# Weighting an expert's rows out of PSUM and adding them by accumulating scatters into one zeroed buffer

### What does this kernel compute?

```python
def hier_moe(h, ...):                      # t: 512 x 1024
    grp_w, grp_idx = lax.top_k(softmax(t @ w_rg + b_rg), 1)
    e_w, e_idx = lax.top_k(softmax(in_grp), 2)
    e_w = e_w / jnp.sum(e_w, axis=-1, keepdims=True)
    combine = jnp.sum(one_hot(expert_id, 32) * (grp_w * e_w)[..., None], axis=1)
    y = jnp.zeros(t.shape, f32)
    for e in range(32):
        he = silu(t @ w_gate[e]) * (t @ w_up[e])
        y = y + combine[:, e:e + 1] * (he @ w_down[e])
    return y
...
x = x + hier_moe(rms_norm(x, norm2_g), ...)
return rms_norm(x, final_norm_g)
```

### What was edited?

The list has four columns in place of two, and the third holds the pick's weight. VectorE multiplies by it as it copies out of PSUM. `y_scratch` has one row for each token and is set to zero early in the kernel. The scatters add to it, and since two experts may add to one row, each scatter waits until the one before it has landed. The end reads four loads of 512 KB in place of eight, and adds once for each tile. The buffers `wts` and `lrow` move into other buffers, and all four tiles' weights are now worked out ahead of the list's scatters. (The loop for experts with more than 64 tokens changes likewise; the inputs here do not enter it.)

```diff
-        list_d = nc.dram_tensor("list_scratch", (NE * S, 2), F32, kind="Internal").ap()
-        y_d = nc.dram_tensor("y_scratch", (2 * S, D), F32, kind="Internal").ap()
+        list_d = nc.dram_tensor("list_scratch", (NE * S, 4), F32, kind="Internal").ap()
+        y_d = nc.dram_tensor("y_scratch", (S, D), F32, kind="Internal").ap()
...
+            sp.wait_ge(zero_ready, 1)
+            for b in range(T):
+                sp.dma_start(y_d[b * P:(b + 1) * P, :].rearrange("p (h n) -> p h n", h=2),
+                             yzero.unsqueeze(1).to_broadcast([P, 2, 512])).then_inc(y_zeroed, 16)
...
             for t in range(T):
-                for r in range(2):
-                    sp.dma_start(ypair[:, t, r], y_d[r * S + t * P:r * S + (t + 1) * P, :]).then_inc(pair_landed[t][r], 16)
+                sp.dma_start(ysum[:, t], y_d[t * P:(t + 1) * P, :]).then_inc(sum_landed[t], 16)
...
-                dve.tensor_copy(Y[:, e % 2], banks[4 + e % 2][:, :]).then_inc(y_ready, 1)
+                if e == 0:
+                    dve.wait_ge(idx_ready, 4)
+                dve.tensor_scalar(Y[:, e % 2], banks[4 + e % 2][:, :], wslot[:, e:e + 1], None, ALU.mult).then_inc(y_ready, 1)
...
             for t in range(T):
                 dve.wait_ge(x_back[t], 16)
-                dve.wait_ge(pair_landed[t][0], 16)
-                link(dve.scalar_tensor_tensor(X[:, t, :], ypair[:, t, 0], wts[:, t, 0:1], X[:, t, :], ALU.mult, ALU.add))
+                dve.wait_ge(sum_landed[t], 16)
+                dve.tensor_tensor(X[:, t, :], ysum[:, t], X[:, t, :], ALU.add).then_inc(x3_ready, 1)
                 if t >= 1:
                     mean_square(t - 1)
-                dve.wait_ge(pair_landed[t][1], 16)
-                dve.scalar_tensor_tensor(X[:, t, :], ypair[:, t, 1], wts[:, t, 1:2], X[:, t, :],
-                                         ALU.mult, ALU.add).then_inc(x3_ready, 1)
-                if t >= 1:
                     root(t - 1)
                     finish(t - 1)
...
             def scatter(e):
                 pool.wait_ge(y_ready, e + 1)
+                if e >= 1:
+                    pool.wait_ge(y_stored[(e - 1) % 2], 16 * ((e + 1) // 2))
                 pool.indirect_dma_start(y_rows, bass.IndirectOffsetOnAxis(ap=sidx[:, e:e + 1], axis=0),
-                                        Y[:, e % 2], None,
-                                        bounds_check=4 * S - 1, oob_is_err=False).then_inc(y_stored[e % 2], 16)
+                                        Y[:, e % 2], None, bounds_check=2 * S - 1, oob_is_err=False,
+                                        compute_op=ALU.add).then_inc(y_stored[e % 2], 16)
```

More of the change, by code:

```diff
@@ L58 @@
 EARLY, MIX_TURN = 3, 8
-OVB = S // BLOCK
+OVB = S // BLOCK - 1
 STACK, ONE_UP, SMALL = 65, 65 + NG + NE, 65 + NG + NE + BLOCK
@@ L269, in encoder_kernel @@
         ropet = sb("ropet", [P, 2, T, HALF])
-        wts = sb("wts", [P, T, 2])
         gidx = sb("gidx", [P, PAIRS], I32)
         rslot = sb("rslot", [P, PAIRS])
-        lrow = sb("lrow", [P, T, 2, 2])
         lf1 = sb("lf1", [P, P])
@@ L343, in encoder_kernel @@
         ri = sb("ri", [P, T * MH])
+        lrow = rs[:, :].rearrange("p (t r c) -> p t r c", t=T, r=2)
+        wts = lrow[:, :, :, 2]
+        wslot = nm[:, 0:NE]
         lfill = sb("lfill", [P, P])
@@ L373, in encoder_kernel @@
         oh = view(G, 2176, (T, 2, NE))
-        lst = G[0:NE, 2048:2304]
+        lst = G[0:NE, 2048:2560]
         lv = view(G, 4352, (3, NE))
@@ L380, in encoder_kernel @@
         ywide = EW[:, :].rearrange("p r w n -> p (r w n)")
-        ypair = view(ywide, 0, (T, 2, D))
+        ysum = view(ywide, 0, (T, D))
+        yzero = MIX[:, 3, 512:D]
         banks = [ctx.enter_context(nc.psum_tensor(f"bank{b}", [P, 512], F32)) for b in range(8)]
@@ L482, in encoder_kernel @@
         moe_done = sem("moe_done")
-        pair_landed = [[sem(f"pair_landed{t}_{r}") for r in range(2)] for t in range(T)]
+        zero_ready = sem("zero_ready")
+        y_zeroed = sem("y_zeroed")
+        weights_ready = sem("weights_ready")
+        sum_landed = [sem(f"sum_landed{t}") for t in range(T)]
         x_back = [sem(f"x_back{t}") for t in range(T)]
@@ L563, in _ @@
             sp.wait_ge(fill_ready, 1)
-            for i in range(2):
+            for i in range(4):
                 sp.dma_start(list_d.rearrange("(p n) o -> p (n o)", p=P)[:, i * P:(i + 1) * P],
                              lfill[:, :]).then_inc(list_filled, 16)
+            sp.wait_ge(zero_ready, 1)
+            for b in range(T):
+                sp.dma_start(y_d[b * P:(b + 1) * P, :].rearrange("p (h n) -> p h n", h=2),
+                             yzero.unsqueeze(1).to_broadcast([P, 2, 512])).then_inc(y_zeroed, 16)
             sp.wait_ge(fnetw_zero, 1)
@@ L603, in _ @@
                 drained(sp, ("mT", c))
+            sp.wait_ge(y_zeroed, 16 * T)
             load_gate_up(RING, RING)
@@ L656, in _ @@
                             sp.wait_ge(held_done, e * (OVB * 3) + k * 3 + 1)
-                            sp.dma_start(ovl[q * BLOCK:(q + 1) * BLOCK, 0:2],
-                                         list_d[bass.ds(e * S + k * BLOCK, BLOCK), :]).then_inc(ov_list, 16)
+                            sp.dma_start(ovl[q * BLOCK:(q + 1) * BLOCK, 0:4],
+                                         list_d[bass.ds(e * S + k * BLOCK + BLOCK, BLOCK), :]).then_inc(ov_list, 16)
                         for w, src in enumerate((w_gate_v, w_up_v)):
@@ L964, in _ @@
                     mm = pe.matmul(ps[:, 0:2], sel4[:, t, 2 * pair - 2:2 * pair].rearrange("p e s -> p (e s)"),
-                                   lrow[:, t, 0, :], start=(t == 0), stop=(t == T - 1))
+                                   lrow[:, t, 0, 0:2], start=(t == 0), stop=(t == T - 1))
                 close_bank(mm, ("ids", pair))
@@ L1015, in expert @@
                     ps = open_bank("listT")
-                    pe.transpose(ps[:, 0:NE], lst[:, 0::2], ident[0:NE, 0:NE])
-                    close_bank(pe.transpose(ps[:, NE:2 * NE], lst[:, 1::2], ident[0:NE, 0:NE]), "listT")
+                    for c in range(3):
+                        mm = pe.transpose(ps[:, c * NE:(c + 1) * NE], lst[:, c::4], ident[0:NE, 0:NE])
+                    close_bank(mm, "listT")
                     drained(pe, "count")
@@ L1235, in _ @@
                     else:
-                        act.wait_ge(list_filled, 32)
+                        act.wait_ge(list_filled, 64)
                     free_bank(act.activation(lf[t % 2], ps[:, 0:P], ACT.Copy), step)
@@ L1271, in _ @@
                     for i in range(2):
-                        act.dma_start(lst[:, i * P:(i + 1) * P],
-                                      list_d.rearrange("(e s) o -> e (s o)", e=NE)[:, 0:2 * BLOCK]).then_inc(list_loaded, 16)
+                        act.dma_start(lst[:, i * 2 * P:(i + 1) * 2 * P],
+                                      list_d.rearrange("(e s) o -> e (s o)", e=NE)[:, 0:4 * BLOCK]).then_inc(list_loaded, 16)
                 if e == 1:
@@ L1316, in _ @@
             dve.wait_ge(first_landed, 64)
-            dve.tensor_copy(lrow[:, :, :, 0], small[:, 41:49].rearrange("p (t r) -> p t r", t=T)).then_inc(row_ready, 1)
             ang = ropet[:, 0]
@@ L1495, in _ @@
                     free_bank(dve.tensor_copy(xnT[:, 4 + tq, :], ps[:, :]), ("O", tq))
+            drained(dve, ("S", T * MH - 1))
+            dve.tensor_copy(lrow[:, :, :, 0], small[:, 41:49].rearrange("p (t r) -> p t r", t=T)).then_inc(row_ready, 1)
             def first_max(vals, k, t, r, onehot, m):
@@ L1511, in weights @@
                 link(dve.reciprocal(wts[:, t, 0:1], sc[:, 8:9]))
-                link(dve.tensor_tensor(wts[:, t, 1:2], wts[:, t, 0:1], sc[:, 4:5], ALU.mult))
+                dve.tensor_tensor(wts[:, t, 1:2], wts[:, t, 0:1], sc[:, 4:5], ALU.mult).then_inc(weights_ready, 1)
             for step in OUT_ORDER:
@@ L1567, in _ @@
                     dve.tensor_copy(dest[:, t, :], rt[:, t, 0, 10:12]).then_inc(dest_ready, 1)
-                    if t < T - 1:
-                        weights(t)
+                    weights(t)
             dve.wait_ge(pick_done, 1)
@@ L1583, in _ @@
                                       gain2[:, 0:4].unsqueeze(2).to_broadcast([P, 4, P]), ALU.mult).then_inc(xe_ready, 1)
-            weights(T - 1)
             ps = filled(dve, "count")
@@ L1622, in read_list @@
                 link(dve.tensor_copy(lv[:, 2], ps[:, 0:NE]))
+                link(dve.tensor_scalar(lv[:, 0], lv[:, 2], float(S + 1), -float(S), ALU.is_ge, ALU.mult))
+                link(dve.tensor_tensor(lv[:, 2], lv[:, 2], lv[:, 0], ALU.add))
                 dve.tensor_scalar(sidx[:, :], lv[:, 2], 2.0, small[:, 40:41], ALU.mult, ALU.add).then_inc(idx_ready, 1)
-                link(dve.tensor_scalar(lv[:, 0], lv[:, 2], float(S + 1), -float(S), ALU.is_ge, ALU.mult))
                 for q in range(2):
                     rows = slice(q * BLOCK, (q + 1) * BLOCK)
```

(24 more changed lines are left out.)

### What does the profiler show before the change?

How to read it: one execution, slowest core, us unless ns; L and a number is a source line. 1 busy time by engine, 2 the same in 40 slices (tenths; PEclk the granted TensorE clock), 3 DMA queues, 4 the chain that set the end, 5 groups by cost and what they waited for, 6 DMA issues and landing times. The chain is left out here.

```text
span 566.8 us, 7263 instructions
## 1 busy us (share of the span) xinstructions
PE 492.7 (87%) x2736; PEld 270.8 (48%) x2736; DVE 215.3 (38%) x529; ACT 144.2 (25%) x337; POOL 91.6 (16%) x104
## 2 busy tenths in 40 slices
PE   4999999997989997999989799999999988788500
PEld 3455544474645554445447455455555544344200
DVE  3227110736686662014853322232222311221157
ACT  4314112427455672122121111111111110110112
POOL 1000001482010000000212123223222222211200
PEclk9999999998999999999995999999999998999955
DMA  8960000100029602930078799999999999999573
GB/s 271 342 188 0 2 1 1 43 4 1 1 85 417 280 1 105 421 142 33 7 250 331 293 403 417 415 418 415 416 416 416 416 415 415 417 416 404 209 291 154
DMA packets 38260, 137.01 MB, mean 242 GB/s; under 512 B 9830, under 2 KB 12966, under 8 KB 30032
## 3 DMA queue, kind: packets, MB, share of 16 engines
q1 hardware_dynamic: 33152, 128.38, 57.9%
q0 software_dynamic: 4976, 8.11, 3.9%
q10 hardware_dynamic: 96, 0.03, 0.0%
HBM read 131.49 MB, written 12.72 MB: 254 GB/s over the span
## 5 line engine op out<-in xcount | busy, mean ns | idle before, releaser
L983 PE MATMUL bank<-EW,WO 128*64 128x256 f32 x640 | 78.0, 399 | 12.1 <-DMA EW<-in_moe_w_up 11.4
L1773 POOL DMA_INDIRECT y_scratch<-G,sidx x32 | 39.1, 1223 | 172.9 <-DVE G L1608 156.8
L983 PEld LDWEIGHTS bank<-EW,WO 128*64 128x64 f32 x640 | 46.7, 143 | 37.2 <-DMA EW<-in_moe_w_up 12.7
L699 PE MATMUL bank<-EW,XT 128*128 128x512 f32 (+1 forms) x192 | 64.1, 495 | 0.0
L909 PE MATMUL bank<-WO,XT 128*128 128x512 f32 x128 | 56.3, 595 | 1.0 <-DVE XT L1495 1.0
L1259 ACT ACTIVATE G<-bank 128x128 f32<-128x128 f32 x32 | 8.9, 277 | 184.4 <-PE bank L983 184.4
L1595 DVE TENSOR_TENSOR G<-G,bank 128x128 f32<-128x128 f32 x32 | 9.2, 287 | 107.6 <-ACT G L1259 107.6
L699 PEld LDWEIGHTS bank<-EW,XT 128*128 128x128 f32 x192 | 32.9, 190 | 31.0 <-issue 31.0
L1608 DVE COPY G<-bank 128x512 f32<-128x512 f32 x32 | 22.1, 691 | 58.1 <-PE bank L996 58.1
L996 PE MATMUL bank<-EW,G 128*64 128x512 f32 x160 | 38.6, 603 | 0.8 <-issue 0.8
L909 PEld LDWEIGHTS bank<-WO,XT 128*128 128x128 f32 x128 | 23.9, 190 | 29.4 <-issue 29.4
(11 more groups left out here) (269 smaller groups left out, 628.9 us busy)
## 6 DMA issues: line engine op xcount, KB each, us to landing
EW<-in_moe_w_gate SPq DMA_DIRECT2D x20, 1024.0 KB, 17.7
EW<-in_moe_w_up SPq DMA_DIRECT2D x20, 1024.0 KB, 24.0
EW<-in_moe_w_down SPq DMA_DIRECT2D x20, 1024.0 KB, 23.9
WO<-in_w_out SPq DMA_DIRECT2D x2, 2048.0 KB, 12.6
MIX<-in_moe_w_gate SPq DMA_DIRECT2D x4, 1024.0 KB, 21.7
MIX<-in_moe_w_up SPq DMA_DIRECT2D x4, 1024.0 KB, 23.1
WO<-in_moe_w_gate SPq DMA_DIRECT2D x4, 1024.0 KB, 15.9
WO<-in_moe_w_up SPq DMA_DIRECT2D x4, 1024.0 KB, 21.3
```

The source lines that it names most:

```text
L699: mm = pe.matmul(ps[:, 0:width], xnT[:, c, t * P:(t + 1) * P], w_in_sb[:, c, col:col + width], start=(c == 0), stop=(c == C - 1))
L983: mm = pe.matmul(bank[BLOCK * m:BLOCK * (m + 1), 0:2 * P].rearrange("p (w n) -> p w n", w=2), xeT[:, buf, c, par * BLOCK:(par + 1) * BLOCK ...
L1773: pool.indirect_dma_start(y_rows, bass.IndirectOffsetOnAxis(ap=sidx[:, e:e + 1], axis=0), Y[:, e % 2], None, bounds_check=4 * S - 1, oob_i ...
```

### How long did it take before?

| what | before |
|---|---|
| time, median of 3 (lowest to highest) | 565.76 us (565.6 to 566.07) |
| the profiled execution's own time | 568.71 us |
| its span | 566.8 us |
| mean granted clock of TensorE | 0.957 |
| TensorE matmul busy | 492.7 us (87%) |
| VectorE busy | 215.3 us (38%) |
| ScalarE busy | 144.2 us (25%) |
| GpSimd busy | 91.6 us (16%) |
| moved by all DMA queues | 137.01 MB |
| by the queue of GpSimd's scatters and gathers | 8.11 MB |

### What was predicted before the run?

TensorE at 6.37 us an expert, then the weight stream at about 8.07 us, bound the kernel; the scatter chain makes the last scatter 20 us late, less 3.5 us at the end: 582 us, predicted as 580 us, range 562 to 604 us.

### What happened to the run time?

The kernel now needs 8.0% more time.

| what | before | after |
|---|---|---|
| time, median (lowest to highest) | 565.91 us (565.6 to 566.23), 4 runs | 612.48 us (607.34 to 616.21), 4 runs |
| ratio to before, 95% interval | | 1.0803 (1.0738 to 1.0869) |
| span of the profiled execution | 566.8 us | 613.3 us |
| mean granted clock of TensorE | 0.957 | 0.921 |
| first and last start of an expert's scatter | 323.8 and 536.3 us | 326.7 and 586.8 us |

The change makes the kernel 46.6 us slower. The profiled spans differ by 46.5 us, and they can be split without a rest. The first scatter starts 2.9 us later, the 31 steps from the first scatter to the last take 260.1 us in place of 212.5 us, 47.6 us more, and from the start of the last scatter to the end of the last norm it is 23.4 us in place of 27.4 us, 4.0 us less. 2.9 + 47.6 - 4.0 is 46.5.

A forecast was written before the change was run, and what follows sets the result against it.

The forecast's parts named there:

- The direction: Whole kernel: slower by over 0.2%, chance 0.68; within 0.2%, 0.06; faster by over 0.2%, 0.26.
- a chain of landings: Expert scatters: each waits for the one before to land, about 7.8 us a cycle, more than TensorE's 6.37 us.
- The order of the limits: While experts run: TensorE sets 6.37 us an expert first, from about 450 us the weight stream sets about 8.07 us.
- The gain at the end: Final part: 0.5 us a tile and the last tile's 1.3 us, with loads halved, about 3.5 us off.
- The length of a step: Scatter chain: landing 7.0 us plus 0.78 us to GpSimd's start, about 7.8 us a cycle.
- likeliest case: Whole kernel: a 7.8 us cycle makes the last scatter 20 us late; less 3.5 us this gives 582 us.
- the adding's price: Scatter landing: reading the destination for each addition makes it longer; 9 us a cycle would give some 605 us.
- side case: Scatter chain: with longer landings from reading the destination, 9 us a cycle would give some 605 us.
- From the step to the time: Expert stage: chain reaches expert 26, not 30, by 526 us; the rest take about 6 us each, last scatter near 557 us.
- The way to the other side: Scatters: one alone lands within 5.5 us, the chain hides behind TensorE, 562 us; faster by over 0.2% had chance 0.26.

### Why was the prediction wrong?

The direction was right, and so was the cause of the loss, a chain of landings; the length of its step was not, nor what a step beyond the weights' pace does to the weight stream. The prediction gave 580 us with a range of 562 to 604 us, and the kernel took 612.5 us.

**What sets the measured time.** Each adding scatter waits for the landing of the one before it (28 of 32 were held up by it), and a step takes 9.24 us in the mean from the 5th scatter to the 25th, longer than TensorE's 6.37 us and than the weight stream's 8 us an expert. So the chain of scatters sets the pace of the stage: the last scatter starts at 586.8 us and not at 536.3 us. TensorE is held back through VectorE, whose scaling of the next tokens stands behind its copy into a buffer that is not free: it waited 40.2 us for scaled tokens, where before it had not waited for them. What shows that it is the step's length: with plain writes, one at a time, the kernel took 573.5 us at a step of 7.59 us. With seven fills of an unused tile by GpSimd put between each landing and the next scatter, which stretched the step to 8.82 us, and no adding anywhere, it took 607.9 us, near the 612.5 us of the change. Neither half of the change does this alone: the wait alone, put into the kernel before, took 574.7 us, and the adding with no wait 579.0 us.

**The order of the limits (right for the kernel before).** It was said that TensorE sets 6.37 us an expert first and the weights about 8 us later. The kernel whose scatters add without waiting shows both paces again, 6.37 us to 442.75 us and longer ones after. In the changed kernel neither sets the pace while the chain does.

**The gain at the end (about right).** 3.5 us was forecast, from 0.5 us a tile, 1.3 us for the last tile and halved loads. From the start of the last scatter to the end of the last norm it is 4.0 us less. A tile takes 3.70 us where it took 4.48 us, 0.78 us less, while the halved loads took away two waits of together 1.0 us and did not bring the first tile sooner: VectorE's first addition starts 3.6 us after the first read, and before it was 3.5 us.

**The length of a step (the step that failed).** The prediction worked its likeliest case out from "a cycle of the chain is about 7.8 us even if adding costs no more than writing", and had the adding's price only as a remark: in the sum it stands at nothing. 7.8 us was about right for a plain write: 7.56 us measured. Adding costs more than writing: from its start on GpSimd to its landing a scatter takes 8.3 us in the median in place of 6.6 us. In this, GpSimd's own part is 1.55 us in place of 0.98 us, and the queue has 2048 more packets to move. The term of the sum should have been 9.24 us; the prediction's own side case, 9 us a cycle for 605 us, was much nearer to the 612.5 us measured, and its range ended at 604 us.

**From the step to the time (wrong in its slope).** For 7.8 us a step the prediction had the last scatter at 557 us, 20 us late. With the wait alone in the kernel before it was 10.1 us late (546.4 against 536.3 us): the first scatter started 1.5 us earlier, the next 24 steps took 7.6 us each, 4.8 us less in all, and the last seven took 41.7 us where the prediction's count gives 45.6 us. Beyond that step the cost is not a straight line. Over the first 24 steps the mean was 7.63, 8.12 and 8.99 us with plain writes and none, two and seven fills of GpSimd in each step. The first difference cost about 15 us for each microsecond of step, the second about 31 us; executions of one and the same of these kernels differ by 3 to 6 us, so the two figures are rough. With seven fills the ring's places came free too late, and the DMA no longer worked all the time (398 GB/s from 350 to 500 us, 416 GB/s with two fills and before). In the changed kernel it was 381 GB/s, of which a part is the adding's own cost to the DMA: 398 GB/s where scatters added without waiting. The prediction let the stream end at 526 us as before. In fact SyncE came to its last weight loads at 533 us, and before at 505 us.

**The way to the other side (wrong).** It was that a scatter alone would land within 5.5 us. Plain scatters, one at a time, still took 6.6 us in the median, only 0.4 us less than before, where two might be under way. With a landing of 7.0 us and a start every 6.37 us two of them overlapped by only 0.6 us there. What they compete with is the weights: in the emptier DMA at the end a plain one landed in 2.3 us, an adding one in 3.7 us. The Trainium skill, "DMA: Bandwidth & Descriptors", section "SWDGE vs HWDGE vs iDMA", says that software and hardware descriptors feed different queues inside each engine, between which the engine goes round. By that rule a scatter takes turns on each engine with the weights, and the traces agree: 6.6 us in the median beside the stream, 2.3 us after it.

The wait itself belongs to the design. The Trainium skill, "DMA: Bandwidth & Descriptors", section "Rules for kernel authors", says that an accumulating DMA reads its destination and writes it later, that another write in between is lost, and that one is to wait for the earlier DMA's semaphore. No run here shows a lost sum: where scatters added without waiting, each pick had a row of its own.

**What stays open.** How much of the longer landing comes from the additional packets, from the reading of the destination and from GpSimd's longer part was not taken apart. Nor was the difference of 4.6 us between the kernel with the stretched step and the changed one.

### What carries over to other kernels?

When transfers are put into a chain, compare a step, which is the landing and the start of the next, with the pace of every engine beside it and of the stream that feeds them, and size it for the transfer that the change issues, not for the one in the trace before: here an adding scatter made a step of 9.24 us, a writing one of 7.59 us, against 6.37 us of TensorE and 8 us of the weights. A chain a little slower than the compute but faster than the weight stream cost 8.5 us; the same chain past the stream's pace cost 41 to 47 us, as it also held back the loads. Saving 4 us at the end could not pay for that.

### What did the runs show of the hardware?

- An indirect scatter that adds took 7024 packets on its queue where the writing one took 4976, for the same 8.1 MB, and kept GpSimd 1.55 us in place of 0.98 us.
- With DMA engines that were full in both, adding scatters left 398 GB/s in all and writing ones 416 GB/s (from 350 to 500 us, no scatter waiting for the one before).
- The granted clock of TensorE fell after its idle time: the mean from 350 to 500 us was 0.99 before and 0.87 in the changed kernel. In the changed kernel TensorE stood still for 4.50 us until 436.26 us. By 438 us the clock had gone from its full level, 2.4 GHz, to the lower one, 1.2 GHz, and from 442 us on it was back at the full one. The view by windows (us; busy time and instructions of PE, PEld, DVE, ACT and POOL; clock, DMA share, GB/s):

```profile
430.00:432.00 2.00, 1.76 (x18) 0.87 (x14) 0.32 (x1) 0.19 (x1) 0.00 (x0) 1.00 0.98 340
438.00:440.00 2.00, 2.00 (x8) 0.47 (x4) 0.00 (x0) 0.01 (x1) 0.00 (x0) 0.50 1.07 369
442.00:444.00 2.00, 2.00 (x22) 1.28 (x20) 0.30 (x2) 0.00 (x0) 1.63 (x2) 1.00 0.88 307
```

  The matmuls of the down projections took 748 ns in the mean for the group with most of them and not 603 ns. Here the wait came first and the lower clock followed. It shows in TensorE's busy time, 511 us for 493 us, although its work is nearly the same (2737 and 2736 matmul records).
- The first scatter started at 322.4, 324.0 and 326.9 us in the three kernels with plain writes one at a time, which have the same code up to there, and at 323.8 us before. The 2.9 us by which it came later after the change lie within that spread.
